# Attention scores in one visit of TensorE instead of two, and two reorderings on VectorE

## The chip, the cores and the metric

One core of a Trainium2 chip runs the whole program. The metric is the device time in microseconds (us), the median of several runs.

## The reference, cut to what matters

Two stacks of two layers each work on 256 tokens of width 1024 in fp32. A layer of the first stack is a feed-forward network (FFN), a hybrid mixer, and a second FFN, each behind a residual and a layer norm. The mixer projects the tokens once and runs three attentions on the result: A (a mixture of dilated bands), B (a band of 128 with a sink) and C (each query keeps its best 64 keys by an index score).

```python
# the index of C, for a block of queries
dots = jnp.einsum('bqhd,bsd->bqhs', qib, k_idx)
score = jnp.einsum('bqhs,bqh->bqs', jax.nn.relu(dots), wb)
...
# every attention, in essence
s = jnp.einsum('...qd,...kd->...qk', q, k) * HEAD_DIM ** -0.5 + mask
p = softmax(s)
o = p @ v
...
merged = sigmoid(ga) * (o_a @ w_br_a) + sigmoid(gb) * (o_b @ w_br_b) + sigmoid(gc) * (o_c @ w_br_c)
return merged @ w_out
```

A layer of the second stack is a mixer of another kind (an attention D with forget gates, a short convolution, a pooling) and an FFN. The convolution is three taps over the tokens, between two products by gates.

## The kernel before

**Phases.** The program is a list of phases: FFN, first mixer, FFN, twice; then second mixer, FFN, twice. Each engine runs its own instruction list in order, and semaphores tie the lists together. The order on each engine is written out by hand.

**Weights.** Weights come in chunks of 128x2048 through a ring of three raw slots, which SyncE's queue fills. ACT rounds a chunk to a high part (`act_split`, L405), VectorE subtracts to get the low part (`dve_split`, L436), and each product with a chunk is three matmuls (high by high, low by high, high by low). VectorE's split frees the raw slot for the load three chunks on; TensorE's last use of a chunk frees the slot of its split parts.

**First mixer, TensorE.** Tokens are two tiles of 128 (`tok` 0 and 1). A panel is 512 columns of the projection, summed over eight row blocks of 128, in two halves `h` of four blocks each. An even panel goes to the two banks `A[0:2]`, an odd one to `O[0:2]`, a bank per `tok`; panel i+2 waits until panel i has been read out (`m_free`). `panel_part(i, h, tok, k0, nk)` does `nk` of the four blocks of a half for one token tile: 3 x `nk` matmuls of 512 columns. Between the panels stand small jobs: transposes of rotated queries and keys (`rope`), scores, transposes of probabilities (`pT`), and value products (`oT`).

**The small banks.** Small jobs take the banks O2, O3, T0, T1 in turn, by their position in the list `jobs1`. A job may write its bank when the job four positions earlier has been read out of it (`take`, a wait on `w_free`). For `pT` of unit 4 that is `pT` of unit 0, which ACT copies out in `p_transposed` (L1395).

**Scores.** A stage has six units (`UNITS`): units 0 and 1 hold four heads each for the first token tile, units 2 to 5 two heads each for the second one, which has twice the keys. A pair of units is written together, the even heads from rows 0 to 63 of the array and the odd heads from rows 64 to 127. `scores(kind, n, pairs)` (matmuls at L1289) does pairs that begin at units 0, 2 and 4. Before, the stages index, C and A run pairs 0 and 2, then a piece of a panel, then pair 4. B does likewise and is not touched.

**Readers.** The index units are copied by ACT through a relu (L1446) into two buffers, and VectorE adds them up (`index_sums`); behind that VectorE searches the top 64 (`top_k`) and copies the queries of B. The scores of C and A are read by VectorE (`logits`, L1703 and L1708). ACT's list in stage C is: exponentials (`exps`, L1384), the splits of two chunks, the tanh of a gate panel (`gate`, L1407), the copies of the transposed probabilities (`p_transposed`), another split, and the rounding of the outputs. In stage A it is the same with other chunks. VectorE divides by the sums (`normalise`) before TensorE transposes (`values`).

**First FFN, VectorE.** The rotary angles are made on VectorE during the first FFN, in two pieces; the second (`dve_angles_end`, L2304 to L2323) stands after the tile step of column block FJ-3. A tile step adds and multiplies the gate and up parts of a column block (L896 to L901), and waits for ACT's copy of the low half out of PSUM.

**Second mixer, VectorE.** After `normalise("D")` VectorE runs the convolution (L2218 to L2233) and then the splits of chunks 12 and 13, which are the two halves of panel 6.

Of the kernel before, what the change touches and what calls it, by code (L numbers as in the profile page):

```python
# [28 lines left out]
TT = SEQ // P  # L29
# [5 lines left out]
FJ = DFF // 256  # L35
# [74 lines left out]
def build_program(nc, d, out):  # L110
    with ExitStack() as ctx:
        def sem(name):
            return ctx.enter_context(nc.semaphore(name))
# [198 lines left out]
        class Mixer:  # L312


            def __init__(self, tag, jobs, order, total, last_chunk, ready_no):
                self.ticket = {job: k for k, job in enumerate(jobs)}
                self.uses = [sum(k % 4 == b for k in range(len(jobs))) for b in range(4)]
                self.order, self.total, self.last_chunk, self.ready_no = order, total, last_chunk, ready_no
                self.panels = len(ready_no)
                self.m_uses = [(total + 1) // 2, total // 2]  # L320
                self.splits = 2 * len(order) + 4
                self.recips = 2 * len(order) + 2 * ("B" in order)
                self.attn = 6 * len(order)
                self.panel_ready = sem(tag + "panel_ready")
                self.m_free = [[sem(f"{tag}m_free{p}{t}") for t in range(TT)] for p in range(2)]
                self.w_ready = [sem(f"{tag}w_ready{b}") for b in range(4)]
                self.w_free = [sem(f"{tag}w_free{b}") for b in range(4)]
                self.smax = sem(tag + "smax")
                self.exp_done = sem(tag + "exp_done")
                self.p_ready = sem(tag + "p_ready")  # L330
                self.rinv_step = sem(tag + "rinv_step")
                self.split_hi = sem(tag + "split_hi")

            def small(self, job):

                k = self.ticket[job]
                return k % 4, SMALL[k % 4], k // 4

# [535 lines left out]
        def dve_ffn(dve, ph, h_scale, prefetch, angles=None):  # L874
# [59 lines left out]
                hT(j + 1, hT_hi, hT_lo)  # L934
            dve_split(dve, ph, g, 25)
            dve_split(dve, ph, g, 26)
            tile_step(FJ - 3, 2 * (FJ - 4))
            if angles is not None:
                angles[1](dve)
            dve_split(dve, ph, g, 27)  # L940
            hT(FJ - 3, hT_hi, hT_lo)
            for i in range(28, 31):
# [100 lines left out]
        ROPES = 6  # L1043
        jobs1 = [("rope", 0, t) for t in range(TT)]
        jobs1 += [("rope", 1, t) for t in range(TT)]
        jobs1 += [("index", u) for u in range(6)]
        jobs1 += [("rope", 2, t) for t in range(TT)]
        jobs1 += [("rope", 3, t) for t in range(TT)]
        jobs1 += [("score", "B", u) for u in range(6)]
# [2 lines left out]
        def value_jobs(n):  # L1052
            return [("pT", n, u) for u in range(6)] + [("oT", n, tile) for tile in range(TT)]
# [6 lines left out]
            return gates[:, u - 4, block * PANEL:(block + 1) * PANEL]  # L1060

        jobs1 += value_jobs("B")
        jobs1 += [("score", "C", u) for u in range(6)] + value_jobs("C")
        jobs1 += [("rope", 5, t) for t in range(TT)]
        jobs1 += [("score", "A", u) for u in range(6)] + value_jobs("A")
        jobs1 += [("mT", n, t) for n in range(2) for t in range(TT)]
        ORDER = "BCA"
        BRANCH_PANELS = [(13 + i, "BCA"[i % 3], i // 3) for i in range(6)]
# [12 lines left out]

            return 2 * i + 1 if i < 13 else 26 + i - 13

        M1 = Mixer("m1_", jobs1, ORDER, 19, panel_chunk, {(i, 0): i + 1 for i in range(19)})

# [43 lines left out]
                sp_chunk(sp, g, 32 + i, halves(32 + i, wo[h, :, :, n * PANEL:(n + 1) * PANEL]))  # L1131


        def pe_common(pe, M, ph, l, ml):
            g = G[ph]

# [13 lines left out]
            def panel_part(i, h, tok, k0=0, nk=4, n=PANEL):  # L1150

                chunk = M.last_chunk(i) - 1 + h
                if k0 == 0 and tok == 0:
                    pe.wait_ge(lo_done, chunk_no(g, chunk) + RING)
                if k0 == 0 and h == 0 and i >= 2:
                    pe.wait_ge(M.m_free[i % 2][tok], l * M.m_uses[i % 2] + i // 2)
                mm = pe_part(pe, slot(ph, chunk), m_banks(i)[tok], tok, 4 * h + k0, nk, h == 0 and k0 == 0,
                             h == 1 and k0 + nk == 4, xT_hi, xT_lo, n, col=k0 * PANEL)
                if k0 + nk == 4:
                    if tok == 1:  # L1160
                        mm.then_inc(chunk_used, 1)
                    elif h == 1:
                        mm.then_inc(M.panel_ready, 1)
# [97 lines left out]
        def pe_mix1(pe, ph, l):  # L1261
            g = G[ph]
            M = M1
            (take, freed, panel, panel_half, panel_part, values, branch, merged_transposes,
             out_products) = pe_common(pe, M, ph, l, l)

            def rope_transposes(r, toks=range(TT)):
                for tok in toks:
                    b, dst = take(("rope", r, tok))

                    pe.wait_ge(rope_done, l * (ROPES * TT) + (r * TT + tok + 1))
                    for q in range(4):
                        mm = pe.transpose(dst[:, q * P:(q + 1) * P], rope_out[:, tok, q * P:(q + 1) * P], ident)
                    mm.then_inc(M.w_ready[b], 1)

            def scores(kind, n, pairs):

                for first in pairs:
                    tile, evens = UNITS[first]
                    keys = P * (tile + 1)  # L1280
                    pair = [take((kind, u) if n is None else (kind, n, u)) for u in (first, first + 1)]
                    for at in range(len(evens)):
                        for parity, (b, dst) in enumerate(pair):
                            h = evens[at] + parity
                            half = slice(64 * parity, 64 * parity + 64)
                            q = qi_T if n is None else Q_OF[n]
                            k = {None: kx_T[half, 3, 0:keys], "C": kx_T[half, 2, 0:keys],
                                 "B": kx_T[half, h // 4, 0:keys], "A": ka_T[half, h // 2, 0:keys]}[n]
                            mm = pe.matmul(dst[:, at * keys:(at + 1) * keys],  # L1289
                                           q[half, h // 2, tile * P:(tile + 1) * P], k, start=True, stop=True)  # L1290
                            if at == len(evens) - 1:
                                mm.then_inc(M.w_ready[b], 1)

            pe_first_panel(pe, ph, g, A, M.panel_ready, MISC_W)
            panel(1)
            rope_transposes(0)
            panel(2)
            rope_transposes(1, (0,))
            panel_part(3, 0, 0, 0, 2)
            rope_transposes(1, (1,))  # L1300
            panel_part(3, 0, 0, 2, 2)
            freed(("rope", 1, 1))
            scores("index", None, (0, 2))
            panel_part(3, 0, 1)
            scores("index", None, (4,))
            panel_part(3, 1, 0)
            panel_part(3, 1, 1)
            rope_transposes(2)
            panel(4)
            rope_transposes(3, (0,))  # L1310
            panel_part(5, 0, 0)
            rope_transposes(3, (1,))
            panel_part(5, 0, 1)
            panel_half(5, 1)
            freed(("rope", 3, 1))
            scores("score", "B", (0, 2))
            panel_part(6, 0, 0)
            scores("score", "B", (4,))
            panel_part(6, 0, 1)
            panel_half(6, 1)  # L1320
            rope_transposes(4)
            panel_half(7, 0)
            values("B")
            panel_half(7, 1)
            scores("score", "C", (0, 2))
            panel_part(8, 0, 0, 0, 2)
            scores("score", "C", (4,))
            panel_part(8, 0, 0, 2, 2)
            panel_part(8, 0, 1)
            panel_half(8, 1)  # L1330
            values("C")
            panel_half(9, 0)
            rope_transposes(5)
            panel_half(9, 1)
            freed(("rope", 5, 1))
            scores("score", "A", (0, 2))
            panel_part(10, 0, 0, 0, 2)
            scores("score", "A", (4,))
            panel_part(10, 0, 0, 2, 2)
            panel_part(10, 0, 1)  # L1340
            panel_half(10, 1)

            for tok in range(TT):
                pe.wait_ge(M.m_free[0][tok], l * M.m_uses[0] + 4)
            values("A")
            panel(11)
            panel(12)
            for i, n, half in BRANCH_PANELS:
                branch(i, n, half)
                if i == 16:  # L1350
                    for tok in range(TT):
                        merged_transposes(0, 2, tok)

            out_products(32)
# [789 lines left out]
        def dve_mix2(dve, ph, l, prefetch):  # L2144
# [118 lines left out]
            logits()  # L2263
            splits(5)
            normalise("D")
            convolve()
            splits(6)
            dve.wait_ge(conv_hi_done, l + 1)
            dve.tensor_tensor(conv_lo[:], tmp[:].rearrange("p (c s) -> p c s", c=2), conv_hi[:].bitcast(F32),
                              ALU.subtract).then_inc(conv_lo_done, 1)  # L2270
# [294 lines left out]
```

## Time and profile before

| | us |
|---|---|
| median of 3 runs | 1962.27 (1961.94 to 1962.35) |
| the profiled execution | 1962.68 |
| its span, first to last instruction | 1960.9 |
| TensorE busy in the span | 1953.7 |
| VectorE busy | 1366.0 |
| ACT busy | 975.9 |

The profile is one execution. Matmuls are pipelined, so their durations overlap, and the distance between two starts tells more than the length of one. A first mixer is traversed twice, from 195 and from about 800 us.

### The profile page before, as it was taken

To read this page: it belongs to the slowest core of one execution; us is meant where nothing else is said; L and a number is where in the kernel's file an instruction comes from. 1 tells how busy PE (TensorE), PEld (TensorE's weight loads), DVE (VectorE), ACT (ScalarE), POOL (GpSimd) and SP (SyncE) were. 2 spreads that over 40 slices of the span, in tenths; PEclk is the share of its full clock that TensorE was granted. 3 is DMA by queue.
4 is the path that set the end of the run, shared out by engine and by line. 5 is a ranking of instruction groups with operands and counts; after the bars stand their busy time and mean duration, and the time that the engine had idled before them with its cause. 6 is when DMAs were issued, how large, how long until landed. Compare 5 with 4: busy or idle time off the path is not lost.

```text
span 1960.9 us, 27537 instructions
## 1 busy us (share of the span) xinstructions
PE 1953.7 (100%) x10376; PEld 1645.7 (84%) x10376; DVE 1366.0 (70%) x1511; ACT 975.9 (50%) x1197; POOL 271.4 (14%) x209
## 2 busy tenths in 40 slices
PE   9999999999999999999999999999999999999999
PEld 8888888888888888878888888888888889888887
DVE  7668698586667666698677668676766667666665
ACT  5445456444454445356544544554455545444443
POOL 0000751110000000562020000413100021230000
PEclk9999999999999999999999999999999999999999
DMA  8764443656565666444475654636555653565663
GB/s 268 235 215 169 151 151 129 215 181 205 193 213 174 192 193 221 144 145 152 151 235 183 193 193 150 200 136 215 177 188 188 209 179 129 178 214 173 192 195 105
DMA packets 239084, 359.26 MB, mean 183 GB/s; under 512 B 16272, under 2 KB 154128, under 8 KB 238992
## 3 DMA queue, kind: packets, MB, share of 16 engines
q1 hardware_dynamic: 238704, 357.63, 55.7%
q8 instruction: 62, 1.02, 0.2%
q10 hardware_dynamic: 288, 0.36, 0.1%
q14 instruction: 30, 0.25, 0.0%
HBM read 356.90 MB, written 1.05 MB: 183 GB/s over the span
## 4 chain that ended last, share of the span: by engine, by line
PE 94%; DVE 4%; ACT 1%; DMA 1%; issue 0%; SPq 0%; POOL 0%; DVEq 0%; ACTq 0%
PE bankO L442 12%; PE bankO L443 12%; PE bankO L444 12%; PE bankT L646 10%; PE bankA L646 10%; PE bankA L442 7%; PE bankA L444 7%; PE bankA L443 7%; PE bankA L650 5%; PE bankT L650 5%; DVE w_lo L436 2%; PE bankT L468 1%; PE bankT L1289 1%; PE bankT L1197 1%; DMA w_raw<-in_ffn_in_dram 1%; PE bankO L1289 0%
## 5 line engine op out<-in xcount | busy, mean ns | idle before, releaser
L436 DVE TENSOR_TENSOR w_lo<-w_raw,w_hi 128x2048 fp32r<-128x2048 f32 x296 | 694.5, 2354 | 316.6 <-ACT w_hi L405 316.4
L405 ACT ACTIVATE w_hi<-w_raw 128x2048 fp32r<-128x2048 f32 x296 | 561.2, 1901 | 293.0 <-PE bankT L650 112.1
L646 PE MATMUL bankA<-xT,w_hi 128*128 128x512 f32 x864 | 271.4, 395 | 0.0
L646 PE MATMUL bankT<-xT,w_hi 128*128 128x512 f32 x864 | 271.3, 395 | 0.0
L650 PEld LDWEIGHTS bankT<-xT,w_lo 128*128 128x128 f32 x864 | 162.3, 188 | 38.4
L650 PEld LDWEIGHTS bankA<-xT,w_lo 128*128 128x128 f32 x864 | 162.3, 188 | 37.9
L442 PE MATMUL bankO<-w_hi,xT 128*128 128x512 f32 x432 | 172.7, 400 | 0.1
L442 PE MATMUL bankA<-w_hi,xT 128*128 128x512 f32 (+1 forms) x432 | 171.5, 397 | 1.3 <-DVE w_lo L436 1.0
L650 PE MATMUL bankA<-xT,w_lo 128*128 128x256 f32 x864 | 169.8, 278 | 0.0
L650 PE MATMUL bankT<-xT,w_lo 128*128 128x256 f32 x864 | 169.7, 278 | 0.0
L443 PE MATMUL bankO<-w_lo,xT 128*128 128x512 f32 x432 | 168.8, 391 | 0.0
L444 PE MATMUL bankO<-w_hi,xT 128*128 128x512 f32 x432 | 168.6, 390 | 0.0
L444 PE MATMUL bankA<-w_hi,xT 128*128 128x512 f32 (+1 forms) x432 | 168.0, 389 | 0.0
L443 PE MATMUL bankA<-w_lo,xT 128*128 128x512 f32 (+1 forms) x432 | 168.0, 389 | 0.0
L1032 POOL TENSOR_TENSOR rstd<-var_eps,minus_half 128x1 f32<-128x1 f32 x20 | 14.0, 700 | 1021.2 <-DVE var_eps L1006 784.6
L646 PEld LDWEIGHTS bankA<-xT,w_hi 128*128 128x128 f32 x864 | 135.6, 189 | 4.3
L646 PEld LDWEIGHTS bankT<-xT,w_hi 128*128 128x128 f32 x864 | 131.5, 189 | 0.0
L442 PE MATMUL bankO<-w_hi,hT_hi 128*128 128x512 f32 x336 | 131.0, 390 | 0.0
L443 PE MATMUL bankO<-w_lo,hT_hi 128*128 128x512 f32 x336 | 130.9, 390 | 0.0
L444 PE MATMUL bankO<-w_hi,hT_lo 128*128 128x512 f32 x336 | 130.7, 389 | 0.0
L805 ACT ACTIVATE th_sb<-hn 128x256 f32<-128x256 f32 x108 | 45.2, 418 | 124.2 <-DVE hn L896 124.2
L442 PEld LDWEIGHTS bankA<-w_hi,xT 128*128 128x128 f32 x432 | 81.1, 188 | 22.4 <-issue 3.3
(400 smaller groups left out, 3349.7 us busy)
## 6 DMA issues: line engine op xcount, KB each, us to landing
w_raw<-in_w_in_dram SPq DMA_DIRECT2D x184, 512.0 KB, 4.6
w_raw<-in_ffn_in_dram SPq DMA_DIRECT2D x170, 512.0 KB, 4.8
w_raw<-in_ffn_out_dram SPq DMA_DIRECT2D x88, 512.0 KB, 4.3
w_raw<-in_w_ffn_in_dram SPq DMA_DIRECT2D x88, 512.0 KB, 4.8
w_raw<-in_w_ffn_out_dram SPq DMA_DIRECT2D x44, 512.0 KB, 4.4
w_raw<-in_w_out_dram SPq DMA_DIRECT2D x16, 512.0 KB, 4.4
w_raw<-in_w_o_dram SPq DMA_DIRECT2D x16, 512.0 KB, 4.1
w_raw<-in_w_br_b_dram SPq DMA_DIRECT2D x8, 512.0 KB, 4.5
```

Of the source, the lines that this page charges most:

```text
L405: act.activation(cut(W_HI[slot(ph, i)], n), cut(w_raw[:, i % RING, :], n), ACT.Copy).then_inc(hi_done, 1)
L436: dve.tensor_tensor(cut(W_LO[slot(ph, i)], n), cut(w_raw[:, i % RING, :], n), cut(W_HI[slot(ph, i)], n).bitcast(F32), ALU.subtract).then_i ...
L442: pe.matmul(dst, hi, whi, start=start, stop=False, skip_group_check=True)
L443: pe.matmul(dst, hi, wlo, start=False, stop=False, skip_group_check=True)
L444: return pe.matmul(dst, lo, whi, start=False, stop=stop, skip_group_check=True)
L468: mm = pe.transpose(T[half][:, q * P:(q + 1) * P], buf[:, tok, kt * P:(kt + 1) * P], ident)
L646: pe.matmul(TILE_BANKS[tile][:, part, :], W_HI[at][:, c:c + P], xT[:, 4 * h + t, :, :], start=first[t], stop=False, skip_group_check=True)
L650: mm = pe.matmul(TILE_BANKS[tile][:, part, 0:SEQ], W_LO[at][:, c:c + P], xT_hi[:, 4 * h + t, :], start=False, stop=last[t], skip_group_che ...
L805: act.activation(th_sb[:, tile * 256:(tile + 1) * 256], gu_sb[:, tile, 0:256], ACT.Tanh, scale=0.5).then_inc(th_ready, 1)
L1032: pool.tensor_tensor(rstd[:, tok, 0:1], var_eps[:, tok, 0:1], minus_half[:, 0:1], ALU.pow).then_inc(rstd_ready, 1)
L1197: mm = pe.matmul(dst[64 * parity:64 * parity + 64, pair * P:(pair + 1) * P], v, transposed_of(n, unit)[:, c:c + P], start=kk == 0, stop=kk ...
L1289: mm = pe.matmul(dst[:, at * keys:(at + 1) * keys], q[half, h // 2, tile * P:(tile + 1) * P], k, start=True, stop=True)
```

## The change

- **Side banks.** The third score pair of C and of A gets the odd panels' banks `O[0:2]`, and that of the index the even panels' banks `A[0:2]`, with semaphores of their own. These jobs leave the ring of four small banks. Before such a pair TensorE waits until the panel that held the banks is read out (panel 2 for the index, 7 for C, 9 for A), and panels 4, 9 and 11 wait until the pair's units are read out.
- **One visit.** The scores of the index, C and A run their three pairs in a row. For the index, the piece of panel 3 that stood before the third pair now follows it. In C and A, the first piece of panel 8 or 10 (two blocks of the first half, token tile 0) now stands ahead of all three pairs.
- **First FFN.** The second piece of the angles moves ahead of the tile step.
- **Second mixer.** The split of chunk 12 moves ahead of the convolution; that of chunk 13 stays behind it.

```diff
@@ class Mixer
-            def __init__(self, tag, jobs, order, total, last_chunk, ready_no):
+            def __init__(self, tag, jobs, order, total, last_chunk, ready_no, side=()):
                 self.ticket = {job: k for k, job in enumerate(jobs)}
-                self.uses = [sum(k % 4 == b for k in range(len(jobs))) for b in range(4)]
+                self.side = {job: (4 + n % 2, n // 2) for n, job in enumerate(side[:4])}
+                self.side.update({job: (6 + n, 0) for n, job in enumerate(side[4:])})
+                self.uses = [sum(k % 4 == b for k in range(len(jobs))) for b in range(4)] + [2, 2, 1, 1]
...
             def small(self, job):
+                if job in self.side:
+                    b, k = self.side[job]
+                    return b, [O[0], O[1], A[0], A[1]][b - 4], k
                 k = self.ticket[job]
                 return k % 4, SMALL[k % 4], k // 4
@@ dve_ffn
-            tile_step(FJ - 3, 2 * (FJ - 4))
             if angles is not None:
                 angles[1](dve)
+            tile_step(FJ - 3, 2 * (FJ - 4))
             dve_split(dve, ph, g, 27)
@@ jobs of the first mixer
-        jobs1 += [("index", u) for u in range(6)]
+        jobs1 += [("index", u) for u in range(4)]
...
-        jobs1 += [("score", "C", u) for u in range(6)] + value_jobs("C")
+        jobs1 += [("score", "C", u) for u in range(4)] + value_jobs("C")
...
-        jobs1 += [("score", "A", u) for u in range(6)] + value_jobs("A")
+        jobs1 += [("score", "A", u) for u in range(4)] + value_jobs("A")
...
+                   [("score", n, u) for n in "CA" for u in (4, 5)] + [("index", u) for u in (4, 5)])
@@ pe_common
+        SIDE_AFTER = {None: 2, "C": 7, "A": 9}
...
+                for name, after in SIDE_AFTER.items():
+                    if M is M1 and k0 == 0 and h == 0 and i == after + 2:
+                        freed(("score", name, 4 + tok) if name else ("index", 4 + tok))
@@ scores
+                    if n in SIDE_AFTER and first == 4:
+                        i = SIDE_AFTER[n]
+                        for tok in range(TT):
+                            pe.wait_ge(M.m_free[i % 2][tok], l * M.m_uses[i % 2] + i // 2 + 1)
@@ pe_mix1
-            scores("index", None, (0, 2))
+            scores("index", None, (0, 2, 4))
             panel_part(3, 0, 1)
-            scores("index", None, (4,))
             panel_part(3, 1, 0)
...
             panel_half(7, 1)
-            scores("score", "C", (0, 2))
             panel_part(8, 0, 0, 0, 2)
-            scores("score", "C", (4,))
+            scores("score", "C", (0, 2, 4))
             panel_part(8, 0, 0, 2, 2)
...
             freed(("rope", 5, 1))
-            scores("score", "A", (0, 2))
             panel_part(10, 0, 0, 0, 2)
-            scores("score", "A", (4,))
+            scores("score", "A", (0, 2, 4))
             panel_part(10, 0, 0, 2, 2)
@@ dve_mix2
             normalise("D")
+            dve_split(dve, ph, g, 12)
             convolve()
-            splits(6)
+            dve_split(dve, ph, g, 13)
```

## Rows read from the trace of the kernel before

**Rows 1.** The page, busy time of TensorE (share of the span, instructions).

```profile
PE 1953.7 (100%) x10376; PEld 1645.7 (84%) x10376; DVE 1366.0 (70%) x1511; ACT 975.9 (50%) x1197; POOL 271.4 (14%) x209
```

**Rows 2.** List of TensorE's waits, whole span: total us, times, longest.

```profile
...
PE bankA L442 <- DVE w_lo L436: 1.0, 2, 0.5
PE bankT L672 <- DVE h_sb L886: 0.8, 2, 0.4
...
```

**Rows 3.** Timeline of TensorE, first mixer of layer 0: start, duration, line, operation, count.

```profile
234.31 0.39 PE L444 MATMUL bankO<-w_hi,xT 128*128 128x512 f32 x1
...
236.03 0.40 PE L443 MATMUL bankO<-w_lo,xT 128*128 128x512 f32 x1
...
241.04 0.39 PE L444 MATMUL bankO<-w_hi,xT 128*128 128x512 f32 x1
...
242.06 0.48 PE L442 MATMUL bankA<-w_hi,xT 128*128 128x512 f32 x1
...
265.25 1.16 PE L1289 MATMUL bankT<-kx_T,qb_T 64*128 64x128 f32 x16
...
297.04 1.16 PE L1289 MATMUL bankT<-kx_T,qc_T 64*128 64x128 f32 x16
...
313.04 1.04 PE L1179 MATMUL bankO<-wide,S_sb 128*128 128x128 f32 x8
...
328.83 1.16 PE L1289 MATMUL bankT<-ka_T,qi_T 64*128 64x128 f32 x16
```

**Rows 4.** The chain that ended last, index stage: start, us on it, what.

```profile
230.85 0.87 PE bankT L1289 x8
...
234.70 1.06 PE bankO L1289 x8
```

**Rows 5.** Timeline of ACT, index stage: the copy of index unit 4.

```profile
240.16 0.60 ACT L1446 ACTIVATE pT<-bankO 128x512 f32<-128x512 f32 x1 [2.52 <-DVE bias_c L1657]
```

**Rows 6.** Timeline of VectorE, stages B, C and A; brackets: idle before, releaser.

```profile
263.08 1.28 DVE L1632 COPY qb_T<-bankO 128x512 f32<-128x512 f32 x2
...
298.38 0.68 DVE L1703 SCALAR_TENSOR_TENSOR S_sb<-bankT,bias_c 128x512 f32<-128x512 f32 x1
...
330.02 0.69 DVE L1703 SCALAR_TENSOR_TENSOR S_sb<-bankT,wide 128x512 f32<-128x512 f32 x1 [1.93 <-PE bankT L1289]
```

**Rows 7.** Timeline of ACT, stages C and A.

```profile
307.41 3.71 ACT L405 ACTIVATE w_hi<-w_raw 128x2048 fp32r<-128x2048 f32 x2
311.02 1.07 ACT L1407 ACTIVATE gates<-bankA 128x512 f32<-128x512 f32 x2
311.99 1.08 ACT L1395 ACTIVATE pT<-bankO 128x512 f32<-128x512 f32 x2
...
343.79 1.08 ACT L1395 ACTIVATE pT<-bankO 128x512 f32<-128x512 f32 x2
```

**Rows 8.** Timeline of VectorE, end of the first FFN.

```profile
144.00 0.69 DVE L896 TENSOR_TENSOR hn<-bankA,hn 128x512 f32<-128x512 f32 x1 [2.01 <-ACT hn L802]
...
148.77 0.22 DVE L2304 TENSOR_SCALAR pT<-pT 128x128 f32<-128x128 f32 x1
...
152.17 2.28 DVE L436 TENSOR_TENSOR w_lo<-w_raw,w_hi 128x2048 fp32r<-128x2048 f32 x1
```

**Rows 9.** Timeline of ACT, end of the first FFN.

```profile
147.84 1.90 ACT L405 ACTIVATE w_hi<-w_raw 128x2048 fp32r<-128x2048 f32 x1
...
160.01 1.92 ACT L405 ACTIVATE own_hi<-w_raw 128x2048 fp32r<-128x2048 f32 x1 [2.02 <-DMA w_raw<-in_ffn_in_dram]
```

**Rows 10.** Timeline of VectorE, second mixer: the convolution's first instruction, then the splits.

```profile
1294.30 0.69 DVE L2218 TENSOR_TENSOR z_pad<-bankA,qb_T 128x512 f32<-128x512 f32 x1
...
1302.07 5.57 DVE L436 TENSOR_TENSOR w_lo<-w_raw,w_hi 128x2048 fp32r<-128x2048 f32 x2
```

**Rows 11.** Timeline of TensorE, start of the execution.

```profile
1.56 5.49 PE L479 MATMUL bankA<-hT_hi 128*128 128x512 f32 x12 [1.56 <-DVE hT_hi L2495]
6.84 0.64 PE L442 MATMUL bankO<-w_hi,xT 128*128 128x512 f32 x1
```

More of the change, by code:

```diff
@@ L325, in __init__ @@
                 self.m_free = [[sem(f"{tag}m_free{p}{t}") for t in range(TT)] for p in range(2)]
-                self.w_ready = [sem(f"{tag}w_ready{b}") for b in range(4)]
-                self.w_free = [sem(f"{tag}w_free{b}") for b in range(4)]
+                self.w_ready = [sem(f"{tag}w_ready{b}") for b in range(8 if side else 4)]
+                self.w_free = [sem(f"{tag}w_free{b}") for b in range(8 if side else 4)]
                 self.smax = sem(tag + "smax")
@@ L1082, in panel_chunk @@
             return 2 * i + 1 if i < 13 else 26 + i - 13
-        M1 = Mixer("m1_", jobs1, ORDER, 19, panel_chunk, {(i, 0): i + 1 for i in range(19)})
+        M1 = Mixer("m1_", jobs1, ORDER, 19, panel_chunk, {(i, 0): i + 1 for i in range(19)},
+                   [("score", n, u) for n in "CA" for u in (4, 5)] + [("index", u) for u in (4, 5)])
         jobs2 = [("f",)] + [("qk", 0, t) for t in range(TT)] + [("fT",)] + [("qk", 1, t) for t in range(TT)]
```

## The prediction

> **What bounds the kernel now.** I read the page's busy shares first, then the list of waits, then the timelines around each edited place. TensorE has work in flight for 1953.7 of 1960.9 us [rows 1], so time is won or lost only where TensorE's own work shrinks or where it stands still. The list of waits names nearly all of its standing still after the start: two waits for a weight split (`w_lo`, 0.5 each at most) and two for an `h_sb` (0.4 each) [rows 2]. No wait falls in the first mixers: there TensorE is exactly on time, and how much later each feeder may come is the question. This I took from the timelines as slack: when the feeder finished, against when TensorE came for it.
>
> **Visits of the scores.** In the index, C and A stages the third score pair now follows the other two without product matmuls between. From the last product before the old second visit to the second product after it is 236.03 - 234.31 = 1.72 [rows 3]. Products run 22 steps in 241.04 - 236.03 = 5.01, 0.228 each [rows 3], so the visit adds 1.72 - 0.46 = 1.26. The pair itself does not vanish: a pair of this form that follows another pair holds the chain for 0.87, against 1.06 for the one that stands alone [rows 4]. Saving per visit: 1.26 - 0.87 = 0.39, call it 0.40. Bounds: 0 (the pair costs the same wherever it stands) to 0.40; I take 0.40, since both rows are of this operation. A page speaks against it: "TensorE: Matmul & The Clock Gate" of the Trainium skill (Step-by-step: what each phase is for) says that weight loads are pulled ahead of running matmuls when row groups don't conflict, by which a switch between products and 64-row scores would be hidden and the visit would save nothing; the row says 0.39. By the rule the sum below would be +1.8 instead of +1.0.
>
> **Index.** No piece moves ahead of the scores, so their first pair comes when it came before. The new waits: the third pair needs panel 2 read out of the A banks; that copy stands ahead of the first pair's copy in ACT's program, so TensorE is not held. Panel 4 needs unit 4 copied out: ACT starts that at 240.16 and takes 0.60 [rows 5], done 240.76; panel 4 starts at 242.06 now [rows 3], 241.66 after. Slack 0.9; unit 5 is wanted only a quarter panel later. If the slack were gone, panel 4's products queue behind that wait, and the whole in-order engine with them. Then 0.40 has to survive the next meeting with VectorE, which is not moved: the scores of B start at 265.25 [rows 3], and the query copies they need end at 263.08 + 1.28 = 264.36 [rows 6]. Slack 0.9, 0.5 after. So -0.40 per layer.
>
> **C and A: a piece moved ahead.** Here half a token's half panel, 6 products x 0.228 = 1.37, now stands before the scores instead of behind the first two pairs. TensorE's sum is the same, but the scores' readers start later, and what TensorE comes back for is the end of a long serial line: VectorE's logits of six units, ACT's exponentials, two weight splits, the gate's tanh, and only then ACT's copies of the transposed probabilities. The transposes of unit 4 write the PSUM bank of unit 0, four jobs back in the ring; the removal of two jobs from the ring leaves that distance the same. So they wait for ACT's first copy.
>
> Before, in C: scores start 297.04, transposes of unit 4 at 313.04 [rows 3], 16.00 later. VectorE starts the logits at 298.38 [rows 6]. ACT ends the exponentials at 307.41, runs the splits and the gate without a pause, and starts the copies at 311.99 [rows 7], 13.61 after the logits' start. One such copy takes 0.60, as the same shape in [rows 5]: done 312.59, slack 0.45. In A VectorE was waiting for the scores, and began 330.02 - 328.83 = 1.19 after they started [rows 3, 6]; its copies started 13.77 after that [rows 6, 7].
>
> After: the scores' readers need 1.19 + 13.61 to 13.77 + 0.60 = 15.40 to 15.56 from the scores' start to the first freed bank. TensorE comes at 16.00 - 1.37 - 0.40 = 14.23. It stands 1.2 to 1.3. Against before: 15.40 to 15.56 + 1.37 - 16.00 = +0.77 to +0.93 per stage. I take +0.80 for each. The saved 0.40 of the visit is already eaten in this; it makes TensorE come earlier to the same wait. While it stands, the transposes of unit 5, the value products, and the next panels are queued behind it; VectorE's and ACT's next splits wait for slots that those panels free, and they shift with it, so nothing gives the time back. ACT being late by the same amount for its split behind the copies is covered: TensorE wants that chunk a whole panel later. The new wait for panels 7 and 9 in the odd banks costs nothing: their tanh starts as the panel ends, and 1.37 of products and two pairs lie in between. Bounds: no stall at all (then each stage gives -0.40) to +0.93.
>
> Per layer -0.40 + 0.80 + 0.80 = +1.20, for two layers +2.4.
>
> **First FFN.** The 3.4 us of angle arithmetic (148.77 to 152.17) move ahead of the tile step, where VectorE had been idle for 2.01 before 144.00 [rows 8]. The tile step starts 1.4 later and ends 0.6 later (its second tile had waited for TensorE anyway). The split that stood behind the angles at 152.17 can now start when ACT's half is done: ACT begins it right after the second tanh, at 147.84 before [rows 9], some 0.6 later after, plus 1.90: 150.4. So 1.7 earlier. That split frees the raw slot of a load that ACT waited 2.02 for, until 160.01 [rows 9], and from there splits, tile step and last step follow each other up to TensorE's 0.4 wait for `h_sb`. The gain shrinks to about 1.2 by VectorE's own queue on the way, still three times the wait. What is late next is TensorE itself. -0.4; bounds 0 to -0.5.
>
> **Second mixers.** The split of chunk 12 moves ahead of the convolution (1294.30 to 1302.07), the split of 13 stays behind it [rows 10]. ACT's half of 12 was written by the start of the convolution, so the first split ends near 1296.6, and TensorE's wait for it of 0.5 per layer [rows 2] goes: -1.0, bounds -0.8 to -1.0. The convolution ends 2.3 later. Its readers (ACT's rounding of it, the split after) and split 13 end where two splits behind it ended before; chunk 13 is wanted only a half panel later, 24 products x 0.228 = 5.5.
>
> **Sum.** +2.4 - 0.4 - 1.0 = +1.0 on the profiled 1962.68 (span 1960.9 and 1.8 around it): 1963.7. That execution is 0.4 above the median of the three, 1962.27, so 1963.3 on that scale. A measurement of this kernel can tell about 0.2%, 3.9 us, from no change.
>
> **Rivals.** (a) *ACT's copies don't hold TensorE.* The gate's second half in A waited a little for TensorE, so the line has some give, and a shorter line by 1.2 removes the stall. Then six visits give 2.4, and with 1.4 from the rest the time is 1962.27 - 3.8 = 1958.5. Against it: ACT shows no pause from 307.41 to the copies. Half the stall gives 1960.9. (b) *The clock falls.* At the very start, behind an idle engine, 12 matmuls of 512 columns take 6.84 - 1.56 = 5.28, 0.44 each [rows 11], half the later pace, as at the lower of the clock's two levels (1.2 and 2.4 GHz). If each of the four new stalls of 1.2 put TensorE back there for as many matmuls, it costs 4 x 12 x 0.21 = 10 us: 1973. It decides if a stall of 1.2 is long enough; the longest later one in this trace is 0.5 [rows 2], so the trace doesn't settle it, but the engine works without a pause before and behind. (c) *The visit saves nothing*, the page's case above. Then index loses its 0.40 twice, and C and A, set by ACT, stay: 1964.1. (d) *Panel 4 waits for the index copies*, by up to 1 us per layer if those slip past their slack: 1965.3.
>
> **Chances.** Forecast 0.62, (a) whole or half 0.20, (b) 0.05, (c) 0.08, (d) 0.05. Range: the forecast's own bounds, with (c), half of (a) and (d): 1959.3 to 1965.3; left out are the whole of (a), about 0.12, and (b). Faster by over 0.2% (below 1958.35) needs (a) whole and a little more: 0.06. Slower by over 0.2% (above 1966.2): (b) and a tail of (d), 0.06. Within: 0.88.
>
> **What would show it.** Right: in the list of waits TensorE's lines for `w_lo` in the second mixers, and the first FFN's `h_sb`, are gone; a new line, TensorE's transposes (or value products) waiting for ACT's `pT` copies, four times about 1.2; the scores of C and A start 1.0 to 1.7 later against the layer's start, and from there all runs late. Wrong: no such line and a span near 1957 (then ACT's line is shorter than I add up); a lower granted clock or a doubled pitch behind the stalls (b); a wait at panel 4 (d).

## The result and the profile after

The changed kernel takes 1964.57 us (median of 22 runs, 1963.98 to 1965.09), the kernel before beside it 1962.23 (22 runs, 1961.61 to 1962.62). The ratio is 1.0012, 95% interval 1.0006 to 1.0017: 2.3 us slower, within the 0.2% that counts as no change, and 1.3 above the forecast of 1963.3. The profiled execution has a span of 1962.8, 1.9 above before's, and a granted clock of 1.00. One of the 12 runs of experiment 8 below took 2137.52 us at a granted clock of 0.85 and is left out of every comparison.

TensorE's busy time fell by 2.3 against [rows 1], but the span grew: the time went into standing still. The page's busy line:

```profile
PE 1951.4 (99%) x10376; PEld 1645.7 (84%) x10376; DVE 1365.3 (70%) x1511; ACT 975.9 (50%) x1197; POOL 275.1 (14%) x209
```

The list of TensorE's waits (total us, times, longest) shows where:

```profile
PE bankO L1190 <- ACT pT L1407: 2.2, 2, 1.1
PE bankT L1190 <- ACT pT L1407: 2.0, 2, 1.0
...
PE bankA L447 <- DVE w_lo L441: 0.7, 2, 0.4
PE bankO L447 <- DVE w_lo L436: 0.7, 1, 0.7
...
PE bankT L677 <- DVE h_sb L891: 0.2, 1, 0.2
```

Of [rows 2] the `w_lo` line of the second mixers is gone, and so is the first FFN's wait for `h_sb` (0.44 at 177.12 before). The other wait for `h_sb`, in the FFN ahead of the second mixers, is still there: 0.20 at 1203.08, where it was 0.37 at 1200.14. New are four waits for ACT's copies `pT`, one in C and one in A of each layer, and two for a `w_lo` inside the first mixers. The one wait of 0.7 is at 6.68, in the start of the execution; such a wait stands in four of the 14 traces, of kernels with the moved scores and without them (experiment 3).

The timeline of TensorE through the first mixer of layer 0 answers to [rows 3] (line numbers are up by 5 to 15):

```profile
229.34 1.16 PE L1304 MATMUL bankO<-kx_T,qi_T 64*128 64x128 f32 x16
230.33 1.03 PE L1304 MATMUL bankT<-kx_T,qi_T 64*128 64x256 f32 x8
231.20 1.03 PE L1304 MATMUL bankA<-kx_T,qi_T 64*128 64x256 f32 x8
...
241.24 0.48 PE L447 MATMUL bankA<-w_hi,xT 128*128 128x512 f32 x1
...
247.34 0.50 PE L447 MATMUL bankA<-w_hi,xT 128*128 128x512 f32 x1 [0.38 <-DVE w_lo L441]
...
264.91 1.16 PE L1304 MATMUL bankO<-kx_T,qb_T 64*128 64x128 f32 x16
...
298.06 1.16 PE L1304 MATMUL bankO<-kx_T,qc_T 64*128 64x128 f32 x16
...
311.45 1.04 PE L1190 MATMUL bankT<-wide,S_sb 128*128 128x128 f32 x8
313.57 1.15 PE L1190 MATMUL bankO<-wide,S_sb 128*128 128x128 f32 x8 [1.08 <-ACT pT L1407]
...
330.79 1.16 PE L1304 MATMUL bankT<-ka_T,qi_T 64*128 64x128 f32 x16
...
344.18 1.04 PE L1190 MATMUL bankO<-wide,S_sb 128*128 128x128 f32 x8
346.22 1.15 PE L1190 MATMUL bankT<-wide,S_sb 128*128 128x128 f32 x8 [1.01 <-ACT pT L1407]
```

Three scores in a row stand at 229.34, 230.33 and 231.20: one visit. Panel 4 follows 241.24 - 229.34 = 11.90 behind the first of them. In C the third transposes come 313.57 - 298.06 = 15.51 behind the scores. The bracket counts from the modelled end of the matmuls before; by the pitch of such jobs, 0.87 (it is the distance from 312.17 to 313.04 before), TensorE was ready at 311.45 + 0.87 = 312.32 and stood 1.25. In A it stood 346.22 - 345.05 = 1.17.

For the index stage three rows of the kernel before are needed that did not stand ahead: the first scores and the first product of panel 4's second half, from the timeline of TensorE, and the split of chunk 9, from that of VectorE.

```profile
229.69 1.16 PE L1289 MATMUL bankO<-kx_T,qi_T 64*128 64x128 f32 x16
...
247.69 0.50 PE L442 MATMUL bankA<-w_hi,xT 128*128 128x512 f32 x1
```

```profile
244.81 2.83 DVE L436 TENSOR_TENSOR w_lo<-w_raw,w_hi 128x2048 fp32r<-128x2048 f32 x1
```

Panel 4 stood 242.06 - 229.69 = 12.37 behind the scores before and stands 11.90 behind them now: the visit gave 0.47. But the second half of panel 4 is 18.00 behind the scores in both kernels. Six microseconds later the gain is gone to the last hundredth. VectorE's timeline says why: the split of chunk 9, queued behind all index sums, ends at 244.45 + 2.83 = 247.28, which is 17.94 behind the scores. Before it ended at 244.81 + 2.83 = 247.64, 17.95 behind them, and the product followed at 247.69: VectorE's line has not moved.

```profile
244.45 2.83 DVE L441 TENSOR_TENSOR w_lo<-w_raw,w_hi 128x2048 fp32r<-128x2048 f32 x1
```

ACT's timeline of C answers to [rows 7]: splits, gate and copies follow each other without a pause, and the first of the copies starts at 312.92.

```profile
308.37 3.70 ACT L410 ACTIVATE w_hi<-w_raw 128x2048 fp32r<-128x2048 f32 x2
311.97 1.05 ACT L1419 ACTIVATE gates<-bankA 128x512 f32<-128x512 f32 x2
312.92 1.08 ACT L1407 ACTIVATE pT<-bankO 128x512 f32<-128x512 f32 x2
```

How far TensorE is behind the kernel before, from the starts of one and the same job in both timelines, gives the account of the whole span:

| at | before | after | late by | so the stage cost |
|---|---|---|---|---|
| first FFN, 24 us | 24.16 | 24.48 | +0.32 | start, varies |
| end of the first FFN | 189.92 | 189.60 | -0.32 | -0.64 |
| scores of B | 265.25 | 264.91 | -0.34 | index: 0.0 |
| end of mixer, layer 0 | 424.03 | 425.49 | +1.46 | C and A: +1.80 |
| end of mixer, layer 1 | 1029.95 | 1033.13 | +3.18 | +1.79 since the FFN's end (+1.39) |
| ahead of second mixers | 1214.39 | 1217.37 | +2.98 | -0.20 |
| end of second mixer 1 | 1400.66 | 1403.06 | +2.40 | -0.58 |
| end of second mixer 2 | 1769.71 | 1771.61 | +1.90 | -0.50 |

### The profile page after: what moved, and what is told of

It is laid out like the page before. It is cut to its first block, busy times and chain, and to the rows that moved or that the text cites. A ratio compares the mean times of both kernels' runs of the same rounds, so it can differ in the third digit from the quotient of the medians.

```text
span 1962.8 us, 27551 instructions
## 1 busy us (share of the span) xinstructions
PE 1951.4 (99%) x10376; PEld 1645.7 (84%) x10376; DVE 1365.3 (70%) x1511; ACT 975.9 (50%) x1197; POOL 275.1 (14%) x209
## 4 chain that ended last, share of the span: by engine, by line
PE 92%; DVE 5%; ACT 2%; DMA 1%; SPq 1%; issue 0%; POOL 0%; DVEq 0%; ACTq 0%
PE bankO L447 12%; PE bankO L449 12%; PE bankO L448 12%; PE bankT L651 10%; PE bankA L651 10%; PE bankA L447 7%; PE bankA L449 7%; PE bankA L448 7%; PE bankA L655 5%; PE bankT L655 5%; DVE w_lo L441 1%; DVE bias_c L1669 1%; ACT w_hi L410 1%; DVE nmax L1720 1%; PE bankT L473 1%; DVE S_sb L1715 1%
```

## The experiments

Two theories stood after this. *Queues*: in C and A it is ACT's serial line that TensorE waits for, and in the index stage VectorE's line of sums, search rounds and splits takes back what TensorE gains. *Rivals*: the probabilities or something else are late in C and A; the index visit never saved anything. Each ratio below is against the kernel before run beside it (1962.27, 1962.53 and 1962.40 in three groups).

**1. The pieces back behind the scores** (the one visit kept).

```diff
-            panel_part(8, 0, 0, 0, 2)
             scores("score", "C", (0, 2, 4))
-            panel_part(8, 0, 0, 2, 2)
+            panel_part(8, 0, 0)
```

(and panel 10 in A likewise.)

> The changed kernel, with the piece of panel 8 and of panel 10 put back behind the scores; the three pairs stay in one visit. Theory (the piece ahead starts the scores 1.37 us later, and ACT's copies of the transposed probabilities hold TensorE for it): the scores of C and A start at the panel's end, the copies are in time or late by at most 0.2, TensorE's waits for ACT of 1.0 to 1.1 at the transposes go, and each of the four stages gains about 0.85 + 0.4 = 1.25 us against the changed kernel, 5 us in all: 1959.5. The third pair's new wait for panel 7 or 9 to be read out costs nothing, as ACT starts that tanh 0.2 after the panel ends and two pairs take 1.85. Rival (the side banks and the shorter ring hold TensorE, wherever the piece stands): the waits stay and the time is that of the changed kernel, 1964.6. Second rival (the third pair now waits for the tanh): a wait at the scores in place of the one at the transposes, 1962 or more.

Measured: 1959.59 us (1958.78 to 1960.37), ratio 0.9987 [0.9978, 0.9996]. The `pT` waits are gone from the list; the two for chunk 9 stay:

```profile
PE bankA L484 <- DVE hT_hi L2506: 1.6, 1, 1.6
PE bankA L447 <- DVE w_lo L441: 0.8, 2, 0.4
PE bankT L677 <- DVE h_sb L891: 0.4, 1, 0.4
```

So it is the piece ahead of the scores that costs, 5.0 us in all, and without it the visit in C and A pays: the scores start at 296.27, the third transposes at 311.90, 15.63 later against 16.00 before.

**2. Chunk 9's split earlier** (in the changed kernel, on ACT and VectorE, from behind the index units to between units 3 and 4).

```diff
                 if u == 2:
                     dve_split(dve, ph, g, 8)
+                if u == 4:
+                    dve_split(dve, ph, g, 9)
...
             index_sums()
-            dve_split(dve, ph, g, 9)
```

(ACT's split of chunk 9 likewise.)

> The changed kernel, with the split of chunk 9 moved on ACT and VectorE from behind the index sums to between units 3 and 4 of them. Theory (the visit saved for the index is lost again 6 us later, because VectorE's split of chunk 9 ends 247.2 and panel 4's second half wants it at 246.8): TensorE's wait of 0.4 for that split goes in both layers, the scores of C start 0.4 earlier each, their readers with them, and 0.9 us in all is gained against the changed kernel: 1963.7. Rival (the saving is lost in some other place behind it, as before the scores of B): the wait moves to VectorE's copies for B and the time stays 1964.6. Second rival (the sums and the search behind them come later by the split's 2.2): the scores of B wait up to 1 us per layer, 1965 to 1966.

Measured: 1965.62 us (1965.17 to 1966.09), ratio 1.0016 [1.0007, 1.0025]: no gain. The medians are 1.0 apart, less than the intervals can tell; the timeline shows the scores of B 264.64 - 228.50 = 36.14 behind those of the index, where the changed kernel has 264.91 - 229.34 = 35.57. The wait for chunk 9 went, and a larger one came at the next panel, whose chunk 10 is split inside the search:

```profile
252.93 0.50 PE L447 MATMUL bankO<-w_hi,xT 128*128 128x512 f32 x1 [0.93 <-DVE w_lo L441]
```

The expectation was wrong in that it took chunk 9's split for the only tight place. In the kernel before, TensorE comes for chunk 10 at 253.65, and VectorE's split of it runs from 251.18 for 2.41, to 253.59: 0.06 of slack.

**3. VectorE's two edits alone** on the kernel before (the first FFN's angles, the second mixer's chunk 12).

> The kernel before, with the two VectorE edits alone: the angles ahead of the tile step in the first FFN, and the split of chunk 12 ahead of the convolution in the second mixers. Theory: TensorE's wait for h_sb in the first FFN goes, 0.6 by the offsets of the two traces, and its two waits for the split go, 0.58 and 0.50: 1.7 us in all, 1960.5. Rival (the gains are passed on to later waits and only seemed to be there because the changed kernel was late already): less than 0.8, above 1961.4.

Measured: 1960.87 us (1960.38 to 1961.11), ratio 0.9992 [0.9983, 1.0001]: -1.4 by the medians, what the prediction gave these two. The interval just reaches no change; that both edits work rests on the waits, which are gone from the list as in the changed kernel.

**4. Experiments 1 and 2 together.**

> The changed kernel, with the pieces of panels 8 and 10 behind the scores and the split of chunk 9 among the index sums. Theory: all six visits keep their 0.4 to 0.45, the two VectorE edits their 1.7, so 2.4 to 2.7 + 1.7 below the kernel before: 1957.9 to 1958.2. Rival (ACT's copies in C and A are the next limit, with a slack of only 0.4 before): C and A give nothing beyond the slack, so 0.2 less per stage, 1958.9; if the copies hold TensorE in full, 1959.7.

Measured: 1960.53 us (1960.00 to 1961.00), ratio 0.9990 [0.9981, 0.9999]. A miss for the reason that experiment 2 showed: two waits of 0.9 for chunk 10.

**5. ACT's second split behind the copies** (in the changed kernel, pieces ahead of the scores).

```diff
-            splits(9)
+            act_split(act, ph, g, 18)
             gate(8, 1)
             p_transposed("C")
+            act_split(act, ph, g, 19)
```

(and chunk 23 in A likewise.)

> The changed kernel, with ScalarE's second split of the stage (of chunk 19 in C, of chunk 23 in A) moved behind the copy of the probabilities' transposes. Theory that ScalarE's line of copies (splits, gates, transposes) is what TensorE waits for in C and A: the four waits of 1.01 to 1.08 us on the copies of pT go, and with them the 0.86 us that each of the four stages lost, so 1964.6 - 4 x 0.86 = 1961.1; up to 1960.4 if the whole waits come back; a little less is given back if the late split now holds a later panel (its wait would be on w_lo). Rival, that VectorE's probabilities are what is late: the transposes' copies start no earlier, the waits stay about 1.0 us and the time stays at 1964.6.

Measured: 1959.72 us (1959.11 to 1960.28), ratio 0.9986 [0.9977, 0.9995]. The four waits are gone; one of 0.4 for `x`, at the end of layer 1's first mixer, is new. ACT's timeline of C shows one split less ahead of the copies:

```profile
308.00 1.91 ACT L410 ACTIVATE w_hi<-w_raw 128x2048 fp32r<-128x2048 f32 x1
309.81 1.20 ACT L1419 ACTIVATE gates<-bankA 128x512 f32<-128x512 f32 x2
310.91 1.08 ACT L1407 ACTIVATE pT<-bankO 128x512 f32<-128x512 f32 x2
```

The gain, 4.85, is about what four stands of 1.25 and 1.17 add up to (4.84), more than the upper end that I had taken from the brackets; that the two agree to 0.01 is chance, as the interval of the ratio spans 1.7 either way. The probabilities were not late; ACT's line was, and one split's place in it decides.

**6. The double piece ahead of the scores.**

```diff
-            panel_part(8, 0, 0, 0, 2)
+            panel_part(8, 0, 0)
             scores("score", "C", (0, 2, 4))
-            panel_part(8, 0, 0, 2, 2)
```

(and panel 10 in A likewise.)

> The changed kernel, with the whole token half panel (12 products, two pieces of 1.37 us) ahead of the scores in C and A instead of one piece. Theory that the work ahead of the scores moves the scores, the probabilities and ScalarE's copies later one for one, while TensorE has nothing to fill the end of the stage: another 1.37 us in each of four stages, 1964.6 + 5.5 = 1970.1, the waits on pT near 2.4 us. Rival, that the copies are held by ScalarE's own earlier work and not by the time of the scores: less than 0.3 us for each stage, so under 1965.8.

Measured: 1971.35 us (1970.18 to 1973.85), ratio 1.0047 [1.0034, 1.0060]; +6.8 against the changed kernel. The waits grew one for one, by 1.36 each:

```profile
PE bankO L1190 <- ACT pT L1405: 4.9, 2, 2.4
PE bankT L1190 <- ACT pT L1405: 4.7, 2, 2.4
```

That is 5.4 of the 6.8. The rest is in one place, C of layer 0. Behind its wait the granted clock fell to about half. A row of the table of windows gives the stretch and its length, the busy time (instructions) of TensorE, its weight loads, VectorE, ACT and GpSimd, then the granted clock, the DMA share and GB/s; the second row holds the stall:

```profile
308.00:311.00 3.00, 3.00 (x20) 2.60 (x19) 2.93 (x8) 2.89 (x6) 0.00 (x0) 1.00 0.00 0
311.00:314.00 3.00, 0.87 (x8) 0.63 (x6) 3.00 (x3) 3.00 (x5) 0.00 (x0) 1.00 0.00 0
314.00:316.00 2.00, 1.69 (x8) 1.57 (x8) 2.00 (x2) 2.00 (x5) 0.00 (x0) 0.54 0.32 36
316.00:318.00 2.00, 2.00 (x24) 1.80 (x24) 0.56 (x1) 1.89 (x3) 0.00 (x0) 0.61 0.93 337
318.00:320.00 2.00, 2.00 (x34) 1.78 (x31) 1.26 (x1) 1.46 (x3) 0.00 (x0) 1.00 1.07 398
```

From the third transposes to panel 9's first product it takes 319.62 - 314.31 = 5.31, where the changed kernel takes 317.42 - 313.57 = 3.85: 1.46 more, and 5.4 + 1.46 makes up the 6.8. The other three stalls, of 2.37 to 2.43, left the pace as it was (353.68 - 349.82 = 3.86 in A). The times of the five runs go with their mean clocks: 1970.18 at 1.000, near the theory's 1970.1, then 1971.27 to 1971.50 at 0.999, and 1973.85 at 0.998.

**7. Splits of chunks 10 and 11 earlier as well** (experiment 4, and two places inside the search).

```diff
-            top_k({2: (lambda: dve_split(dve, ph, g, 10),), 5: (lambda: dve_split(dve, ph, g, 11),)})
+            top_k({1: (lambda: dve_split(dve, ph, g, 10),), 3: (lambda: dve_split(dve, ph, g, 11),)})
```

> The changed kernel with the pieces of C and A back behind the scores, chunk 9's split between index units 3 and 4, and the splits of chunks 10 and 11 in the first and third round of the top-k search in place of the second and fifth. Theory that the index stage's 0.45 us is lost again only at VectorE's splits of these chunks: it now reaches the end of each layer, so 0.9 us under the run with the pieces back (1959.6), 1958.7, and the waits on w_lo in the first mixer are gone. Rival, that VectorE's line of index sums and search rounds sets the pace as a whole: a wait for another of its results takes the place, and the time is 1959.6 or, with the search later by the splits ahead of it, up to 1960.6.

Measured: 1960.07 us (1959.63 to 1961.05), ratio 0.9989 [0.9980, 0.9997]. The rival's outcome: no wait for `w_lo` is left in the first mixer, and a third takes its place, at the scores of B, 0.95 in layer 0 and 0.40 in layer 1. Layer 0:

```profile
264.78 1.16 PE L1304 MATMUL bankO<-kx_T,qb_T 64*128 64x128 f32 x16 [0.95 <-DVE qb_T L1643]
```

**8. B's scores in one visit too** (experiment 7, the piece of panel 6 behind the scores; their third pair in banks `O[0:2]`, free behind panel 5).

```diff
-            scores("score", "B", (0, 2))
+            scores("score", "B", (0, 2, 4))
             panel_part(6, 0, 0)
-            scores("score", "B", (4,))
```

(The job list and the semaphores for these banks are left out here.)

> The kernel of the splits of chunks 9 to 11, with the scores of stage B in one visit as well (the piece that stood between them behind them). Theory that each visit of scores costs TensorE 0.40 to 0.45 us for the change between the products and the scores: 0.8 us under the run before it, 1957.9. Rival, that B's readers, VectorE first, set its end: no gain, 1958.7, or a wait on VectorE's results in B in its place, up to 1960.

Measured: 1960.29 us (1959.65 to 1960.70), ratio 0.9988 [0.9979, 0.9997]: no gain, though not for the rival's reason. TensorE got it: from the scores of B to those of C it takes 296.48 - 265.10 = 31.38, against 296.58 - 264.78 = 31.80 in experiment 7, 0.42 less. Then it stands in C, where it has come too early for ACT's line:

```profile
312.75 1.15 PE L1192 MATMUL bankT<-wide,S_sb 128*128 128x128 f32 x8 [0.48 <-ACT pT L1406]
```

**9. One search round less** (experiment 7; the kernel leaves out the last of the eight rounds, so its result is another).

```diff
-                for rnd in range(TOPK // 8):
+                for rnd in range(TOPK // 8 - 1):
```

> The kernel of the splits of chunks 9 to 11 with one of the eight rounds of the top-k search left out (the search then keeps 56 keys in place of 64), 1.22 us less work for VectorE between the index sums and the copy of qb_T. Theory that VectorE's unbroken line from the first index sum to that copy sets when the scores of B can start, so that TensorE's 0.45 us is lost against it: the wait of 0.95 us on qb_T goes in both layers, 1960.07 - 1.9 = 1958.2. Rival, that something else holds TensorE there (another wait appears on w_lo or pT): not under 1959.6.

Measured: 1958.04 us (1957.25 to 1959.56), ratio 0.9978 [0.9969, 0.9987]. No wait on VectorE is left in the first mixer, and the scores of B start 263.15 - 228.34 = 34.81 behind those of the index, where it was 265.25 - 229.69 = 35.56 before. The mechanism is the theory's; that its sum of 1958.2 came out is partly luck. It took 0.95 for both layers, and layer 1 had 0.40. By the starts, the way from the index to B is 1.01 shorter in layer 0 and 0.48 in layer 1 than in experiment 7, and another 0.17 and 0.24 came between the scores of C and of A. There experiment 7 had stood 312.43 - 311.33 - 0.87 = 0.23 ahead of the third transposes of C, and this kernel stands 310.60 - 309.69 - 0.87 = 0.04.

**10. The same on the kernel before, as a control.**

> The kernel before with the same search round left out, as a control. Theory: there TensorE reaches the scores of B 0.6 us behind the copy of qb_T and waits for nothing, so 1.22 us less on VectorE's line moves nothing that TensorE waits for: 1962.3 within 0.4. Rival, that VectorE's line already sets the pace of the kernel before: 1.2 us less per layer, 1959.9.

Measured: 1962.30 us (1961.69 to 1962.93), ratio 1.0000 [0.9991, 1.0009]. The round that is left out is worth nothing where TensorE doesn't come early. (By [rows 3] and [rows 6] TensorE reaches B 0.9 behind that copy, not 0.6.)

**11. The copy of `qb_T` earlier** (experiment 7, ahead of the last two rounds).

```diff
-            top_k({1: (lambda: dve_split(dve, ph, g, 10),), 3: (lambda: dve_split(dve, ph, g, 11),)})
-            rope_copy(3)
+            top_k({1: (lambda: dve_split(dve, ph, g, 10),), 3: (lambda: dve_split(dve, ph, g, 11),),
+                   6: (lambda: rope_copy(3),)})
```

> The kernel of the splits of chunks 9 to 11 with the copy of qb_T moved ahead of the last two rounds of the search. Theory that it is VectorE's line as a whole and not the place of this copy: the scores of B start 0.9 us earlier, but the split of chunk 12 ends where it ended (266.67 us in that run), and panel 6 waits for it instead, so 1960.1 within 0.4. Rival, that the place of the copy alone was the loss: 1958.2.

Measured: 1959.76 us (1959.62 to 1960.46), ratio 0.9987 [0.9978, 0.9996]. The scores of B come 34.81 behind the index, as in experiment 9, and then the wait moves to the next thing in VectorE's line, chunk 12's split:

```profile
266.33 0.50 PE L447 MATMUL bankA<-w_hi,xT 128*128 128x512 f32 x1 [0.88 <-DVE w_lo L441]
```

**12. The index alone in one visit** (the kernel before with nothing else of the change).

> The kernel before with the index scores alone in one visit (nothing of C, A, or of VectorE's two edits). By the prediction's term 0.40 us for each layer, 1961.5. By the theory that VectorE's line takes it back at chunk 9's split: panel 4 starts 0.45 us earlier, its second half waits 0.4 us, and the time is that of the kernel before, 1962.3 within 0.3.

Measured: 1962.43 us (1961.80 to 1963.05), ratio 1.0000 [0.9991, 1.0009]. Panel 4's second half is again 247.13 - 229.13 = 18.00 behind the scores, behind a wait:

```profile
247.13 0.50 PE L446 MATMUL bankA<-w_hi,xT 128*128 128x512 f32 x1 [0.39 <-DVE w_lo L440]
```

That is layer 0. In layer 1 the split of chunk 9 took 2.37 and not 2.83, TensorE didn't wait for it, and 0.35 of the gain reached the scores of B (870.32 - 835.11 = 35.21 behind the index). It was lost at the next split: TensorE stood 0.44 for chunk 12 at panel 6, and the scores of C came 902.64 - 835.11 = 67.53 behind the index, against 902.95 - 835.59 = 67.36 before. Once a gain did last: in layer 0 of experiment 6, with the same short split, 0.35 of it was kept up to the scores of C.

Best of the kernels that do the whole computation is experiment 1 (experiments 5 and 11 within its interval): 0.13% below the kernel before, less than the 0.2% of the bound.

## Why the prediction was right, and where it was not

**The class and the sign of the sum were right.** +1.0 was forecast, +2.3 measured by the medians, +1.9 by the spans. The errors of the terms partly cancel, which is luck: by the table the index cost 0.8 more than forecast, C and A together 0.4 more, and VectorE's two edits gave 0.3 more.

**C and A: right, in mechanism and size.** Forecast: TensorE stands 1.2 to 1.3 and each stage loses 0.77 to 0.93. Measured: it stood 1.25 and 1.17, and the third transposes came 15.51 behind the scores of C, in the forecast 15.40 to 15.56. By the offsets of the third transposes C cost 0.87 and A 0.86, somewhat over the 0.80 that was taken. A sign that was named, scores 1.0 to 1.7 later against the layer's start, holds in C (1.37) and not in A (2.31), because the index had given nothing and C had cost more. Experiments 1, 5 and 6 show the cause from three sides: take the piece away, shorten ACT's line, double the piece.

**Index: this step failed.** The prediction gave it -0.40 for each layer; it was worth 0 (experiment 12), 0.8 over two layers and most of the miss. The visit's price itself was right: 0.47 came at panel 4. What failed is the sentence "Then 0.40 has to survive the next meeting with VectorE, which is not moved: the scores of B". That was not the next meeting. Between panel 4 and B stand three splits of VectorE that TensorE wants, of chunks 9, 10 and 11, in the same line as the index sums and the search; chunk 10's had 0.06 of slack, and chunk 9's, which ended 247.28 where TensorE came at 247.34 after, sets its start. The premise behind it was the reading "No wait falls in the first mixers". The list of waits counts from modelled ends and hides short stands: in the kernel before, the steps at chunk 9 are 247.39 to 247.69 to 248.03, 0.64 for two products where experiment 9, with that split out of the way, takes 246.03 - 245.58 = 0.45. TensorE was already being held there by about 0.2, so there was no slack to use. I looked at the feeder of the next *job* of the changed kind and not at the feeders of each *product* on the way. Nor would one moved split have done: experiments 2, 4, 7 and 11 push the wait from chunk 9 to chunk 10, to `qb_T`, to chunk 12, and only less work on VectorE (experiment 9) ends it. VectorE's line there is continuous. From the first index sum at 231.51 its timeline before shows no pause over 0.1, and from 245 to 265 it is busy for 20.00 of 20.00 us by the table of windows (the third busy time):

```profile
245.00:265.00 20.00, 20.00 (x93) 16.12 (x91) 20.00 (x56) 8.89 (x7) 19.41 (x14) 1.00 0.50 159
```

It starts when the first index scores are copied, which one visit doesn't make earlier, and so it ends when it ended. A row of busy shares of this stretch would have shown it ahead of the run. (Experiments 9 and 11 gain 0.75 up to B and not only the visit's 0.47. Of the other 0.28, 0.24 lies between the first products of panels 4 and 5, 253.65 - 242.06 = 11.59 before and 251.60 - 240.25 = 11.35 in experiment 9: for the most part it is the hidden stand at chunk 9.)

**First FFN.** Forecast -0.4. From 24.16 and 24.48 to the transposes of `h_sb` it takes 177.12 - 24.16 = 152.96 before and 176.83 - 24.48 = 152.35 after; in two runs without the edit (experiments 10 and 12) 152.84 and 152.75. So -0.4 to -0.6, and the wait is gone. VectorE's timeline, against [rows 8]: the angles come first, the split at 150.57 and not 152.17, as forecast to 0.2.

```profile
145.62 0.68 DVE L901 TENSOR_TENSOR hn<-bankA,hn 128x512 f32<-128x512 f32 x1
...
150.57 2.29 DVE L441 TENSOR_TENSOR w_lo<-w_raw,w_hi 128x2048 fp32r<-128x2048 f32 x1 [0.93 <-ACT w_hi L410]
```

**Second mixers.** Forecast -0.5 each; -0.58 and -0.50. Chunk 12's split starts at 1297.28, the convolution behind it at 1299.48, and no wait is left.

**The rivals.** (a) is refuted: the waits came in full. (b) did not happen; the granted clock stayed 1.00 behind stalls of 1.2. That it can happen is shown by experiment 6, in one stall of four that were twice as long, at 1.46 and not 2.5 us. (c) is refuted by the 0.47: a visit has a price. The rule named there, weight loads pulled ahead, did not hide the change from 128-row products to 64-row scores here. Another page of the Trainium skill speaks the other way ("TensorEngine Tiling (Array Packing)", Key Properties: a change of the tiling mode drains TensorE); it gives no price, and the rows here do: 0.47 in the index, 0.37 in C (experiment 1), 0.42 in B (experiment 8). That a drain is what costs it, no run here shows. (d) did not show: no wait for the index copies at panel 4.

**What is not settled:** why the FFN ahead of the second mixers gave 0.20. It lies at the wait for `h_sb` there, which fell from 0.37 to 0.20, but what made VectorE's `h_sb` come sooner was not traced; nor was why the split of chunk 9 takes 2.83 in most traces and 2.4 in two places.

## What to carry to other kernels

A saving on the busiest engine lasts only to the first product whose feeder is exactly on time. Before adding one up, list every operand that the engine takes from the other engines until the end of the stage, with its slack; where another engine is busy without a pause across that stretch, expect little or nothing of the saving, and expect that reordering that engine moves the wait. A short list of waits is no proof of slack; the distance between the feeder's end and the product's start is. And work put ahead of a producer is not free because the sum is the same: here it delayed the whole serial line behind it, one for one, and the cheapest cure may be one item less in that line ahead of the copy that is awaited.

## What the runs showed of the hardware

Clock: of four stalls of TensorE of 2.37 to 2.44 us, each between stretches of continuous work, one brought the granted clock down to 0.54 and 0.61 in the next two slices of 2 us, the lower of the two levels for most of them, at a cost of 1.46 us; the other three, and all stalls of 1.0 to 1.25, left it at 1.00. VectorE's order: the same sums and splits took longer in experiment 7's order. The line from the first index sum to the end of the `qb_T` copy took 264.48 - 230.78 = 33.70 in layer 0, against 264.36 - 231.51 = 32.85 before, and 33.15 against 32.95 in layer 1. In layer 0 a pause of 0.31, which the profile puts to issue, is part of it; in layer 1 there is no such pause.
